# Decode attention in an inference step: softmax turned four slots earlier, values weighed from slot 28, two more weight buffers

## The diff under test

The exponentials of the decode scores are turned (`turn_probs`) after slots 26 and 27 instead of in slot 33, into the first two banks of `aux` instead of the last two, and copied in slots 27 and 28. The eight value pieces are weighed in slots 28 to 35 instead of 34 to 40, and GpSimd issues their fetches between other products. The weighed sums gather in bank 2 of `aux`, others move to bank 3. The copies of k and v that are written out get spaces of their own, and two more weight buffers are laid over space that has been freed: one over `prob`, `key_t` and `score` and one over `k_t`, opened after 31 and 35 slots have been used. The sums of the convolution are spread anew, and a few steps of the first MLP blocks come one slot later. The lines marked "over the space of" shorten the new layouts.

```diff
-MORE = 4
+MORE, SPARE = 4, 2
     free = [(0, s) for s in range(RAW)] + [(V1 + k + 1, RAW + k) for k in range(MORE)]
+    free += [(V0 + 3, RAW + MORE), (U3 + 3, RAW + MORE + 1)]
...
+        (_, spare_1), (_, spare_1_lo), over the space of prob, prob_t, key_t and score
+        (spare_0,), (spare_0_lo,), over the space of k_t
-        (z_row,), (att_t,) = aliased(...)
+        (v_kept,), (z_row,) = aliased(...)
+        (att_t,), (tmp,) = aliased(...)
...
@@ gpsimd @@
             pool.wait_ge(ext_ok, 3)
             for n in range(4):
                 conv_product(n)
+            for i in range(PIECES + 2, PIECES + 6):
+                load_piece(i)
             pool.wait_ge(ext_ok, 6)
             pool.wait_ge(state_ok, 1)
-            for n in range(4, 7):
-                conv_product(n)
-            load_piece(PIECES + 2)
-            for n in range(7, 10):
-                conv_product(n)
-            load_piece(PIECES + 3)
-            for n in range(10, N_UNITS):
+            conv_product(4)
+            load_piece(PIECES + 6)
+            conv_product(5)
+            load_piece(PIECES + 7)
+            for n in range(6, N_UNITS):
                 conv_product(n)
             pool.dma_start(ext_out, ext[:, :, :]).then_inc(ext_done, 16)
-            load_piece(PIECES + 4)
             pool.wait_ge(kv_taken, 12)
-            for i in range(PIECES + 5, 2 * PIECES):
-                load_piece(i)
...
@@ tensor @@
             def turn_probs(half):
-                    pe.wait_ge(s_v, 1)
-                    pe.wait_ge(qu_ok, Q_B + U_B)
+                    pe.wait_ge(kt_a, 2 * PIECES)
+                    pe.wait_ge(kt_v, 2 * PIECES)
                 for t in range(8):
-                    last = transpose(aux[:, 2 + t // 4, P * (t % 4):P * (t % 4 + 1)],
+                    last = transpose(aux[:, t // 4, P * (t % 4):P * (t % 4 + 1)],
...
             for i in range(U2, V0):
+                    if i in (U2 + 2, U2 + 3) and part == 3:
+                        turn_probs(i - U2 - 2)
                     if i == U3 and part == 1:
                         turn_narrow(4)
+                    if i == U3 and part == 3:
+                        weigh_piece(0)
+                    if i == U3 + 1 and part == 3:
+                        turn_new_probs()
+                        weigh_piece(1)
+                    if i == U3 + 3 and part == 1:
+                        weigh_piece(2)
             for i in range(V0, O0):
                     if i == V0 and part == 1:
                         turn_narrow(5)
+                        weigh_piece(3)
                     if i == V0 and part == 3:
                         score_prompt(0)
                     if i == V0 + 1 and part == 0:
-                        turn_probs(0)
+                        weigh_piece(4)
                     if i == V0 + 1 and part == 3:
-                        turn_probs(1)
                         score_prompt(1)
-                    if i == V0 + 2 and part == 1:
-                        turn_new_probs()
+                        weigh_piece(5)
                     if i == V0 + 2 and part == 3:
-                        weigh_piece(0)
-                    if i == V0 + 3 and part == 1:
-                        weigh_piece(1)
-                    if i == V1 and part == 0:
-                        weigh_piece(2)
+                        weigh_piece(6)
+                    if i == V0 + 3 and part == 2:
+                        weigh_piece(7)
                     if i == V1 and part == 3:
-                        weigh_piece(3)
                         turn_prompt(0)
                     if i == V1 + 1 and part == 2:
-                        weigh_piece(4)
                         turn_prompt(1)
                     if i == V1 + 2 and part == 1:
-                        weigh_piece(5)
                     if i == V1 + 3 and part == 0:
-                        weigh_piece(6)
...
             project_out(O0)
-            weigh_piece(7)
...
@@ scalar @@
+                if i in (U2 + 3, U3):
+                    copy_exps(i - U2 - 3)
-                if i == V0 + 1:
-                    copy_exps(0)
-                    copy_exps(1)
...
@@ vector @@
-            SUMS_IN = {U2 + 3: (0,), U3 + 2: (1,), V0: (2, 3), V0 + 1: (4,), V0 + 2: (5, 6), V0 + 3: (7, 8, 9), V1: (10, 11)}
+            SUMS_IN = {U2 + 2: (0,), U2 + 3: (1,), U3 + 2: (2,), U3 + 3: (3,), V0 + 1: (4, 5), V0 + 2: (6, 7),
+                       V0 + 3: (8, 9), V1: (10, 11)}
+                if i in (U2 + 3, U3):
+                    copy_exps(i - U2 - 3)
-                if i == V0 + 1:
-                    copy_exps(0)
...
-                if i == V0 + 1:
-                    copy_exps(1)
```

More of the change, by code:

```diff
@@ L168, in build_step @@
             [("x_raw", [P, KT, T], F32)])
-        (x2_n,), (prob, prob_t), (key_t, score) = aliased(
+        (x2_n,), (prob, prob_t), (_, spare_1), (_, spare_1_lo), (key_t, score) = aliased(
             [("x2_n", [NO, D], F32)],
             [("prob", [P, 4, T], F32), ("prob_t", [P, 2, 3, P], F32)],
+            [("below", [P, 2, N_H, P], F32), ("spare_1", [P, CW], F32)],
+            [("below_lo", [P, 2, N_H, P], F32), ("spare_1_lo", [P, CW], F32R)],
             [("key_t", [P, 2, N_H, P], F32), ("score", [P, PAST + DEC], F32)])
-        (x_sq, x_sq_next), (u, u_tanh, prod), (x2_op, h_op, up_c, relu, sq_relu, x2_g), (v_t, v_nat) = aliased(
+        (x_sq, x_sq_next), (u, u_tanh, prod, k_kept), (x2_op, h_op, up_c, relu, sq_relu, x2_g), (v_t, v_nat) = aliased(
             [("x_sq", [P, KC, T], F32), ("x_sq_next", [P, KC, T], F32)],
-            [("u", [P, 16, NU], F32), ("u_tanh", [P, 8, NU], F32), ("prod", [P, 2, OWN, TAPS], F32)],
+            [("u", [P, 16, NU], F32), ("u_tanh", [P, 8, NU], F32), ("prod", [P, 2, OWN, TAPS], F32),
+             ("k_kept", [P, N_H, NU], F32)],
             [("x2_op", [P, KT, 2, NO], F32R), ("h_op", [P, 2, KC, LO0 + NO], F32R), ("up_c", [2 * NO, 2, BLK], F32),
@@ L181, in build_step @@
             [("v_t", [P, 4, T], F32), ("v_nat", [P, 3, D_ATTN], F32)])
-        (z_row,), (att_t,) = aliased([("z_row", [2 * NO, 2, BLK], F32)], [("att_t", [P, N_PAGES, 4, 16], F32)])
+        (v_kept,), (z_row,) = aliased([("v_kept", [P, N_H, NU], F32)], [("z_row", [2 * NO, 2, BLK], F32)])
         rstd = sb("rstd", [P, T])
-        tmp = sb("tmp", [P, 4, T])
+        (att_t,), (tmp,) = aliased([("att_t", [P, N_PAGES, 4, 16], F32)], [("tmp", [P, 4, T], F32)])
         warm = sb("warm", [P, 1])
@@ L189, in build_step @@
         q_blk = sb("q_blk", [P, N_H, 32])
-        k_t = sb("k_t", [P, N_H, T])
+        (spare_0,), (spare_0_lo,), (k_t,) = aliased(
+            [("spare_0", [P, CW], F32)], [("spare_0_lo", [P, CW], F32R)], [("k_t", [P, N_H, T], F32)])
         ext = sb("ext", [P, 8, 2 * PRE + NO])
@@ L228, in build_step @@
         pages_ok = sem("pages_ok")
-        raw_in = [sem(f"raw_in{r}") for r in range(RAW + MORE)]
+        raw_in = [sem(f"raw_in{r}") for r in range(RAW + MORE + SPARE)]
         page_in = [sem(f"page_in{r}") for r in range(RING)]
@@ L264, in build_step @@
         y_ok, y_done = sem("y_ok"), sem("y_done")
-        k_kept, v_kept, kv_done, ext_done = sem("k_kept"), sem("v_kept"), sem("kv_done"), sem("ext_done")
+        k_kept_ok, v_kept_ok = sem("k_kept_ok"), sem("v_kept_ok")
+        k_done, v_done, ext_done = sem("k_done"), sem("v_done"), sem("ext_done")
         keys_of = cache_k.rearrange("n (s g) c -> (n s) (g c)", g=GRP)
@@ L281, in build_step @@
         N_UNITS = 8 + DEC
-        kept = tmp[:].rearrange("p a t -> p (a t)")[:, 0:2 * N_H * NU].rearrange("p (v h t) -> p v h t", v=2, h=N_H)
         def raw_at(i, cols=slice(0, CW)):
-            return raw[:, HOME[i], cols] if HOME[i] < RAW else more[:, HOME[i] - RAW, cols]
-        def lo_at(i, cols=slice(0, CW)):
-            return w_lo[:, HOME[i], cols] if HOME[i] < RAW else more_lo[:, HOME[i] - RAW, cols]
+            if HOME[i] < RAW:
+                return raw[:, HOME[i], cols]
+            if HOME[i] < RAW + MORE:
+                return more[:, HOME[i] - RAW, cols]
+            return (spare_0, spare_1)[HOME[i] - RAW - MORE][:, cols]
+        def lo_at(i, cols=slice(0, CW)):
+            if HOME[i] < RAW:
+                return w_lo[:, HOME[i], cols]
+            if HOME[i] < RAW + MORE:
+                return more_lo[:, HOME[i] - RAW, cols]
+            return (spare_0_lo, spare_1_lo)[HOME[i] - RAW - MORE][:, cols]
         block = ctx.enter_context(nc.Block())
@@ L328, in _ @@
             sp.wait_ge(y_done, 16 * 4)
-            sp.wait_ge(kv_done, 16 * 2)
+            sp.wait_ge(k_done, 16)
+            sp.wait_ge(v_done, 16)
             sp.wait_ge(ext_done, 16)
@@ L375, in _ @@
             pool.wait_ge(k_ok, N_H)
-            pool.tensor_copy(kept[:, 0], k_t[:, :, 0:NU]).then_inc(k_kept, 1)
-            pool.wait_ge(k_kept, 1)
-            pool.dma_start(k_out, kept[:, 0]).then_inc(kv_done, 16)
+            pool.tensor_copy(k_kept[:], k_t[:, :, 0:NU]).then_inc(k_kept_ok, 1)
```

(96 more changed lines are left out.)

## The program it belongs to

```python
z = rms_norm(x, attn_norm) @ w_in                 # q | k | v | u
q, k, v, u = split(z); q, k = rms_norm(q), rms_norm(k)
k_past = cache_k[page_table]; v_past = cache_v[page_table]
s = einsum('bqhd,bkhd->bhqk', q, k_all) * HEAD_DIM ** -0.5
p = softmax(where(k_pos <= q_pos, s, NEG_INF))
a = p[:, :, 0] - lam * p[:, :, 1]                 # two halves of each head pair
o = einsum('bqhk,bkhe->bqhe', a, v_all)
c = silu(layer_norm(depthwise_conv(glu(u), 31 taps)))
x = x + concat(rms_norm(o) * 0.8, c) @ w_out
y = x + square(relu(rms_norm(x) @ w_up)) @ w_down
```

## The kernel as it stood

| | |
|---|---|
| measured | 695.14 us (692.38 to 696.43) |
| profiled execution, slowest core | 694.33 us, span 692.7 us |
| TensorE matmul busy | 539.3 us (78%) |
| VectorE / ScalarE busy | 513.8 us (74%) / 426.9 us (62%) |
| moved by DMA | 214.83 MB, mean 310 GB/s |
| 300 to 500 us | DMA share 1.00, 340 GB/s |
| first wide matmul of slot 32 (V0) | at 182.06 us |
| chain that ended last | DMA 42%, PE 23%, DVE 15%, issue 10%, ACT 9% |

### Profiler output for the unedited kernel

How to read it: one execution, slowest core, us unless ns; L and a number is a source line. 1 busy time by engine, 2 the same in 40 slices (tenths; PEclk the granted TensorE clock), 3 DMA queues, 4 the chain that set the end, 5 groups by cost and what they waited for, 6 DMA issues and landing times.

```text
span 692.7 us, 8887 instructions; the slowest of 8 cores (685.4 to 692.7 us)
## 1 busy us (share of the span) xinstructions
PE 539.3 (78%) x3068; PEld 361.3 (52%) x3068; DVE 513.8 (74%) x401; ACT 426.9 (62%) x364; POOL 51.6 (7%) x45
## 2 busy tenths in 40 slices
PE   0988999987998899887889767667676667767675
PEld 0867688654686675444544444344344344444343
DVE  2788554567998357996898877776877777787777
ACT  4777633647441439876777666656666665666665
POOL 0001011113455110000000000000000000000000
PEclk9999999999999899998999999999999999999999
DMA  8999986988847999999999999999999999999992
GB/s 240 333 344 336 339 273 212 296 283 268 250 149 260 312 298 328 324 344 341 345 339 333 343 342 345 340 337 338 341 343 340 337 337 341 346 334 346 330 334 83
DMA packets 33821, 214.83 MB, mean 310 GB/s; under 512 B 3516, under 2 KB 3772, under 8 KB 9292
## 3 DMA queue, kind: packets, MB, share of 16 engines
q1 hardware_dynamic: 31056, 195.80, 84.2%
q0 software_dynamic: 2720, 18.44, 8.1%
HBM read 213.00 MB, written 1.23 MB: 309 GB/s over the span
## 4 chain that ended last, share of the span: by engine, by line
DMA 42%; PE 23%; DVE 15%; issue 10%; ACT 9%; DVEq 0%; ACTq 0%; SPq 0%; POOL 0%; POOLq 0%
DMA raw<-w_all 32%; DVE w_lo L1191 9%; DMA more<-w_all 7%; ACT w_hi L931 7%; PE acc L873 3%; PE acc L470 3%; PE acc L472 2%; PE acc L471 2%; DMA page<-cache_v,rows 2%; PE aux L850 2%; PE aux L494 2%; PE aux L851 1%; DVE more_lo L1191 1%; DMA page<-cache_k,rows 1%; PE acc L747 1%
## 5 line engine op out<-in xcount | busy, mean ns | idle before, releaser
L1191 DVE TENSOR_TENSOR w_lo<-raw,w_hi 128x2048 fp32r<-128x2048 f32 x131 | 309.1, 2364 | 93.6 <-ACT w_hi L931 93.0
L931 ACT CAST w_hi<-raw 128x2048 fp32r<-128x2048 f32 x131 | 248.9, 1903 | 108.7 <-DMA raw<-w_all 65.0
L1191 DVE TENSOR_TENSOR more_lo<-more,w_hi 128x2048 fp32r<-128x2048 f32 x51 | 116.8, 2290 | 33.3 <-ACT w_hi L931 33.3
L850 PE MATMUL aux<-w_hi,x_op 128*72 128x512 f32 x256 | 103.7, 405 | 42.3 <-DVE w_lo L1191 25.9
L931 ACT CAST w_hi<-more 128x2048 fp32r<-128x2048 f32 x51 | 97.1, 1903 | 43.9 <-DMA more<-w_all 37.9
L873 PE MATMUL acc<-w_hi,h_op 128*100 128x512 f32 x248 | 72.1, 413 | 56.6 <-DVE w_lo L1191 31.7
L470 PE MATMUL acc<-a,w_hi 128*128 128x276 f32 x256 | 78.1, 305 | 23.6 <-DVE w_lo L1191 20.2
L873 PEld LDWEIGHTS acc<-w_hi,h_op 128*100 128x100 f32 x248 | 37.2, 168 | 91.2 <-issue 81.8
L850 PEld LDWEIGHTS aux<-w_hi,x_op 128*72 128x72 f32 x256 | 36.4, 142 | 82.8 <-issue 65.4
L472 PE MATMUL acc<-a,w_lo 128*128 128x276 f32 x256 | 75.3, 294 | 0.0
L471 PE MATMUL acc<-a,w_hi 128*128 128x276 f32 x256 | 75.3, 294 | 0.0
(11 more groups left out here) (221 smaller groups left out, 584.1 us busy)
## 6 DMA issues: line engine op xcount, KB each, us to landing
raw<-w_all SPq DMA_DIRECT2D x131, 1024.0 KB, 19.5
more<-w_all SPq DMA_DIRECT2D x52, 1024.0 KB, 27.1
x_raw<-x_t SPq DMA_DIRECT2D x4, 552.0 KB, 17.4
raw<-w_all SPq DMA_DIRECT2D x4, 256.0 KB, 23.9
cst<-constants POOLq DMA_DIRECT2D x1, 420.0 KB, 17.1
ext_out<-ext POOLq DMA_DIRECT2D x1, 384.0 KB, 8.1
x<-x_own POOLq DMA_DIRECT2D x1, 288.0 KB, 8.4
y_out<-x SPq DMA_DIRECT2D x4, 72.0 KB
```

What stands on the lines that cost most here:

```text
L850: mm(aux[0:2 * NO, b % 2, :], op, w_hi[:, i % HI, cols], start=kt == 0, stop=False)
L931: copy(w_hi[:, i % HI, :], raw_at(i)).then_inc(hi_ok, 1)
L1191: v.tensor_tensor(lo_at(i), raw_at(i), w_hi[:, i % HI, :].bitcast(F32), ALU.subtract).then_inc(lo_ok, 1)
```

## Measured

The edit saved 1.1% of the run time.

The changed kernel takes 686.45 us (median of 10 runs, 684.5 to 692.19), against 694.59 us before (692.38 to 698.22). The ratio is 0.9894, 95% interval [0.9865, 0.9923]: 8.1 us or 1.1% faster. The forecast was 681 us, so the gain is 8 us where 14 were forecast.

What follows compares the result with a forecast made beforehand. It took engines to bound 170 to 220 us and bytes at 340 GB/s the rest: 18.5 + 6.2 = 24.7 us offered to a 19.9 us gap, 14 counted as filled, 695.1 - 14 = 681 us, 8 in 10 between 675 and 689.

Steps and rivals of the forecast that it cites:

- the end moves by whatever traffic is put into that gap: After 220 us transfers are full at 340 GB/s, so traffic moved into the 19.9 us unused before shortens the kernel; 14 us counted.
- six value fetches: Six of eight value pieces, fetched after 204.7 us before, would start by about 195 us: 6 x 3.1 = 18.5 us of traffic.
- two chunks: The new weight buffers, opened at 182 and about 209 us, would let two more weight chunks in early, 6.2 us.
- The eight weighings enter a stretch where TensorE is full, but the stall that they replace is longer: Weighings of about 1 us each, the first near 172 us, would replace a 13.95 us TensorE stall on a value piece.
- The forecast's way to a slower kernel: Six pieces each 5 us late cost TensorE 30 us, less the old stall of 14: about 700 us; slower had chance 0.07.

## Afterwards

### Why the direction was right and the size was not

**The main cause of the gain is the two new weight buffers.** With the change complete but without them the kernel took 694.6 us, the time of the kernel before (694.8 us beside it); with one of them 691.2 us; with both 686.45 us. In all of these TensorE leaves the input projection (the first 40 weight chunks) near 254 us, on average between 253.1 and 255.2 us. What has been loaded by then can't be more than the chunks used plus the buffers there are: 11 before, 13 after. From there to the end the transfers are full, at about 340 GB/s, and a chunk on board early is 3.1 us less at the end. By 260 us the kernel before had moved 73.2 MB and the changed one 75.7 MB, and 2.5 MB are 7.4 us at that rate, of the 8.1 us measured.

**The step that failed: "the end moves by whatever traffic is put into that gap".** The forecast took the 19.9 us in which the transfer engines stood idle between 170 and 220 us as room for six value fetches (18.5 us) and two chunks (6.2 us), and counted 14 us as filled. The gap was filled, and better than that: averaged over the cores, the unused time from 180 to 220 us fell from 16.4 to 1.0 us. But a fetch that moves forward gains only if a weight chunk can take its old place, and a chunk needs a free buffer. In the stretch that the fetches left, 220 to 260 us, unused time rose from 1.5 to 6.8 us, and to 10.0 us without the new buffers. Over 160 to 260 us the kernel before left 21.4 us unused (3.5 + 16.4 + 1.5) and the changed kernel without new buffers 20.7 (8.3 + 2.4 + 10.0). The idle time had been moved, and the limit was the buffers.

The 686.45 us still lie within the forecast's 675 to 689 us, and in part by luck: three quarters of the traffic that the forecast counted (18.5 of 24.7 us) were the moved fetches, which by themselves gained nothing that can be told from noise.

**The two parts work together, as far as the runs show it.** With the buffers, but with the value pieces fetched and weighed as late as before, the kernel took 689.7 us: a gain of 5.1 us, with the transfers full from 220 to 260 us (0.5 us unused). The early fetches are worth 0.2 us alone (ratio 0.9983, interval [0.9953, 1.0013]) and 3.2 us on top of the buffers. The 3.2 us are not clear of noise, as the intervals of the two kernels overlap (0.9888 to 0.9950 and 0.9865 to 0.9923); the loaded bytes, 74.9 against 75.7 MB, point the same way. The forecast added the two as one sum of traffic, which is right only while neither limit binds.

**Two chunks of 3.1 us were about the right size.** The forecast counted 6.2 us for the buffers; they gave 8.2 us on top of the early fetches and 5.1 us without them.

**"The eight weighings enter a stretch where TensorE is full, but the stall that they replace is longer": the stall was misread.** The 13.95 us are the landing of one piece. TensorE was at work for most of it and waited 3.4 us for pieces on that core, 2.5 us on average, against 4.5 us in the changed kernel. So no stall of 14 us was there to be replaced. The first weighing came at 174.7 us on average (forecast 172), but the last fetch was issued at 214.4 us on the slowest core, where 195 us was forecast. It waits for the sixth weighing, and the weighings lie 4 to 9 us of TensorE's own work apart: of the 47.9 us from the first to the last, only 4.5 us are waits for pieces.

The forecast also missed a new wait of 6.3 us before the first weighing, for VectorE's copy of the exponentials; with the transfers' 0.15 share from 170 to 180 us it looks like the place where the missing gain went. It isn't. With those copies moved ahead of the convolution's sums the wait fell to 2.4 us on average and the first weighing came 5.4 us earlier. But the waits for value pieces rose from 4.5 to 8.2 us, the rest went into work at a lower granted clock, the last weighing started when it had (222.7 us, against 222.6), and the kernel took 686.65 us. With seven eighths of seven pieces' weighing left out, some 3 us of TensorE work, it took 686.1 us, and the last weighing started at 222.2 us; that is too small a step to tell whether less work on TensorE would help.

**The forecast's way to a slower kernel didn't happen.** It needed each of six value pieces to come 5 us late, 30 us in all. The waits for pieces were 4.5 us on average.

The Trainium skill says in "Perfetto Trace Analysis", Optimization Strategy, that consistent bubbles, one gap that repeats on the engine that should be saturated, can mean that there isn't enough SBUF or PSUM for the next tile to be allocated. The runs agree in part: between 160 and 260 us the transfer engines left 21.4 us unused before the change, 20.7 and 21.2 us with the early fetches and none or one of the new buffers, and 16.3 us with both. One buffer made the kernel faster without shrinking the gaps.

From the last weighing on, TensorE's own work holds the start of the output projection at 253 us. On every core of the changed kernel it is busy for 38.6 of the 40 us from 220 to 260 us, and from 224 to 253 us it waits 0.9 us on average. On the slowest core (length, busy us and instructions of PE, PEld, DVE, ACT and POOL, granted clock, DMA share, GB/s):

```profile
220.00:260.00 40.00, 38.60 (x311) 35.68 (x304) 28.76 (x40) 18.58 (x24) 8.56 (x10) 1.00 0.83 265
```

Left open: how much a third page buffer, or fetches issued by an engine with nothing in front of them, would take out of the 4.5 us of waits before that, and whether the start of the output projection would follow. Neither was tried.

### What to carry to other kernels

Idle transfer time is room only for what has a place to land. Before counting a gap as gain, ask what will fill the place that the moved traffic leaves: count the bytes that can be on board when the stage ends (chunks used plus buffers) and not only the idle time before. An engine's wait inside such a stage is worth taking out only if the stage's end moves with it; here one experiment took out 4 us of waiting and the end stayed.

### What the runs showed of the hardware

A value piece of 1.05 MB, 3.1 us of transfer at 340 GB/s, took 12 to 14 us to land while weights filled the transfer engines, in three different kernels (14.00 us, 12.67 us, 12.66 us), and 8.06 us when it was issued at 180.47 us, right after a stretch (175 to 180 us) in which their share was 0.00. The Trainium skill has it in "DMA: Bandwidth & Descriptors", Issuing engines are not separate DMA queues, that transfers started by different engines run on the same 16 DMA engines and interleave. These landings agree.

VectorE and GpSimd slowed each other down. On VectorE's timeline of the changed kernel (start, us) the same low part takes 2.29 us before GpSimd's four products begin, and 3.95, 3.16 and 2.81 us beside them; on GpSimd's, four products take 14.70 us together, 3.7 us each, and one alone later 2.19 us.

```profile
157.90 2.29 DVE L1207 TENSOR_TENSOR w_lo<-raw,w_hi 128x2048 fp32r<-128x2048 f32 x1 [2.78 <-ACT w_hi L947]
...
161.70 3.95 DVE L1207 TENSOR_TENSOR w_lo<-raw,w_hi 128x2048 fp32r<-128x2048 f32 x1 [0.56 <-ACT w_hi L947]
...
166.67 3.16 DVE L1207 TENSOR_TENSOR w_lo<-raw,w_hi 128x2048 fp32r<-128x2048 f32 x1
...
171.18 2.81 DVE L1207 TENSOR_TENSOR w_lo<-raw,w_hi 128x2048 fp32r<-128x2048 f32 x1
```

```profile
161.29 14.70 POOL L371 TENSOR_TENSOR prod<-ext,cst 128x992 f32<-128x992 f32 x4 [9.35 <-DVE ext L1318]
...
200.52 2.19 POOL L371 TENSOR_TENSOR prod<-ext,cst 128x992 f32<-128x992 f32 x1
```

The Trainium skill states this in "GPSIMD Engine Reference", Specifications: GpSimd's path to SBUF is shared with VectorE, and VectorE's instructions with two SBUF inputs contend for it. The low part has two (`raw` and `w_hi`), and the trace agrees.
